# Output projection started on two row tiles before the last merged column, and an expert tile's rows handed on by halves

**Profiler page.** The page is one execution under the profiler, slowest core; times in us unless marked ns, Lnnn a source line. Parts: engine busy times, 40 slices in busy tenths (PEclk is TensorE's granted clock), DMA queues, the critical chain, the costliest instruction groups (busy, mean ns, idle before and its releaser), DMA issues.

```text
span 1152.9 us, 15776 instructions
## 1 busy us (share of the span) xinstructions
PE 1091.3 (95%) x5984; PEld 930.8 (81%) x5985; DVE 711.8 (62%) x1018; ACT 484.0 (42%) x606; POOL 83.5 (7%) x106
## 2 busy tenths in 40 slices
PE   5899999999999998999899989988999999999994
PEld 1688989999999996666789978876888878888871
DVE  5898882621212114466766556677378889898838
ACT  1632122233233323422542120233468888888815
POOL 3000000000000000000002210010001212112030
PEclk9999999999999999999999989889999999999997
DMA  8755622222212252202440062334769999999763
GB/s 344 302 188 214 219 74 73 74 74 73 74 63 84 72 166 73 74 1 80 130 201 1 1 238 90 119 135 167 292 255 369 417 389 404 401 407 431 331 235 149
DMA packets 41199, 215.67 MB, mean 187 GB/s; under 512 B 3489, under 2 KB 18061, under 8 KB 28985
## 3 DMA queue, kind: packets, MB, share of 16 engines
q1 hardware_dynamic: 33385, 188.52, 42.6%
q0 software_dynamic: 4448, 14.88, 3.7%
q10 hardware_dynamic: 3316, 11.58, 2.6%
HBM read 193.41 MB, written 21.55 MB: 186 GB/s over the span
## 4 chain that ended last, share of the span: by engine, by line
PE 82%; DVE 7%; DMA 5%; ACT 3%; issue 1%; SPq 1%; POOL 0%; DVEq 0%; POOLq 0%; ACTq 0%
PE bank L979 22%; PE bank L980 21%; PE bank L981 21%; DMA z<-h_d,a_col 4%; PE bank L970 3%; PE bank L1133 2%; PE bank L1314 2%; DMA z<-x_cols 2%; PE bank L1151 1%; PE bank L1039 1%; PE bank L1153 1%; DVE r L1673 1%; PE bank L1288 1%; DVE r L1670 1%; PE bank L1247 1%
## 5 line engine op out<-in xcount | busy, mean ns | idle before, releaser
L979 PE MATMUL bank<-hT_hi,w_hl 128*128 128x320 f32 x832 | 258.2, 310 | 0.0
L980 PE MATMUL bank<-hT_lo,w_hl 128*128 128x320 f32 x832 | 257.1, 309 | 0.0
L981 PE MATMUL bank<-hT_hi,w_hl 128*128 128x320 f32 x832 | 257.1, 309 | 0.0
L979 PEld LDWEIGHTS bank<-hT_hi,w_hl 128*128 128x128 f32 x832 | 156.2, 188 | 7.1 <-issue 6.9
L980 PEld LDWEIGHTS bank<-hT_lo,w_hl 128*128 128x128 f32 x832 | 156.2, 188 | 0.0
L981 PEld LDWEIGHTS bank<-hT_hi,w_hl 128*128 128x128 f32 x832 | 156.2, 188 | 0.0
L1440 DVE TENSOR_TENSOR w_hl<-r,w_hl 128x1024 fp32r<-128x1024 f32 x52 | 63.6, 1223 | 141.3 <-ACT w_hl L666 141.3
L666 ACT ACTIVATE w_hl<-r 128x1024 fp32r<-128x1024 f32 x52 | 54.7, 1054 | 79.3 <-PE bank L981 79.3
L1854 DVE TENSOR_TENSOR g_hl<-z,g_hl 128x2048 fp32r<-128x2048 f32 x32 | 72.0, 2288 | 20.9 <-ACT g_hl L848 20.9
L705 ACT ACTIVATE z<-bank,cols 128x320 f32 (+1 forms) x52 | 27.4, 528 | 122.7 <-PE bank L981 122.7
L1854 DVE TENSOR_TENSOR d_hl<-z,d_hl 128x2048 fp32r<-128x2048 f32 x30 | 67.4, 2288 | 16.9 <-ACT d_hl L848 16.9
(11 more groups left out here) (353 smaller groups left out, 2035.2 us busy)
## 6 DMA issues: line engine op xcount, KB each, us to landing
z<-w_gate_rows SPq DMA_DIRECT2D x16, 2048.0 KB, 11.2
z<-w_up_rows SPq DMA_DIRECT2D x16, 2048.0 KB, 10.9
z<-w_down_rows SPq DMA_DIRECT2D x16, 2048.0 KB, 10.7
r<-w_in_blocks SPq DMA_DIRECT2D x26, 1024.0 KB, 4.8
z<-w_ada_blocks SPq DMA_DIRECT2D x8, 2048.0 KB, 8.3
y_d<-r ACTq DMA_DIRECT2D x17, 512.0 KB, 10.9
y_d<-zeros SPq DMA_DIRECT2D x1, 4608.0 KB, 19.4
r<-w_ada_blocks SPq DMA_DIRECT2D x4, 1024.0 KB, 8.4
```

Of the source, the lines that this page charges most:

```text
L979: MM(dst, sta(0), mov(0), start=start, stop=False)
L980: MM(dst, sta(0), mov(1), start=False, stop=False)
L981: return MM(dst, sta(1), mov(0), start=False, stop=stop)
```

**Starting point.**

| | before |
|---|---|
| median of 3 runs | 1154.54 us (1153.26 to 1156.0) |
| profiled execution, own time | 1154.91 us |
| its span | 1152.9 us |
| TensorE busy (PE) | 1091.3 us, 95% |
| VectorE busy (DVE) | 711.8 us, 62% |
| ScalarE busy (ACT) | 484.0 us, 42% |
| chain that ended last, by engine | PE 82%, DVE 7%, DMA 5%, ACT 3% |

**Reference program.**

```python
merged = sigmoid(g_a) * y_a + sigmoid(g_b) * y_b          # 640 x 1024
x  = LN(ALPHA * x + gate1 * (merged @ w_out))             # the projection
h2 = x * (1 + scale2) + shift2
probs = softmax(h2 @ w_router + b_router)                 # 16 experts in 4 groups, best group, top 2 in it
for e in range(16):
    a = silu(h2 @ w_gate[e]) * (h2 @ w_up[e])             # 1024 -> 512
    y = y + combine[..., e:e+1] * (a @ w_down[e])         # 512 -> 1024
x  = LN(ALPHA * x + gate2 * y)
```

**Patch.** The first two tiles of the projection sum columns 0 to 6 each, then column 7 each, and the wait for all gated columns moves behind them. In the experts the counters `hg_turned` and `hgT_ready` count halves instead of tiles: ScalarE rounds the first bank as soon as its four transposes are done, VectorE follows it bank by bank, and the gate products wait for the first half ahead of product group 0 and for the second ahead of group 4.

```diff
                 with pool.If(j < last_one + 1):
                     pool.wait_ge(hg_full, 16 * j)
-                    pool.wait_ge(hg_turned, j)
+                    pool.wait_ge(hg_turned, 2 * j)
                     gather(j)
...
             def rows_high(j):
-                act.wait_ge(hg_turned, j + 1)
                 for n in range(2):
+                    act.wait_ge(hg_turned, 2 * j + n + 1)
                     A(hgT_hl[:, 0, n * 512:(n + 1) * 512], bank[2 + n][:, :], ACT.Copy).then_inc(rows_hi, 1)
...
+            def out_part(n, tt, ks):
+                i = n * NT + tt
+                for k in ks:
+                    if tt == 0:
+                        pe.wait_ge(wo_lo_done, n * KT + k + 1)
+                    if i == 0:
+                        pe.wait_ge(merged_lo_done, k + 1)
+                    last = three(bank[OB[i % 4]][:, :], lambda i: (merged_hi, merged_lo)[i][:, k, tt * P:(tt + 1) * P],
+                                 lambda i: (wo_hi, wo_lo)[i][n][:, k, :], k == 0, k == KT - 1)
+                return last
+
+            for tt in range(2):
+                out_part(0, tt, range(KT - 1))
+            for tt in range(2):
+                out_part(0, tt, (KT - 1,)).then_inc(o_mm, 1)
             pe.wait_ge(y_gated, KT)
             pe.wait_ge(misc_loaded, 16 * 10)
             for n in range(2):
-                for tt in range(NT):
+                for tt in range(2 if n == 0 else 0, NT):
                     i = n * NT + tt
                     if i >= 4:
                         pe.wait_ge(o_out, i - 3)
-                    for k in range(KT):
-                        if tt == 0:
-                            pe.wait_ge(wo_lo_done, n * KT + k + 1)
-                        if i == 0:
-                            pe.wait_ge(merged_lo_done, k + 1)
-                        last = three(bank[OB[i % 4]][:, :], ...)
-                    last.then_inc(o_mm, 1)
+                    out_part(n, tt, range(KT)).then_inc(o_mm, 1)
...
                     for k in range(4):
                         last = turn(bank[2 + n][:, k * P:(k + 1) * P], hg[:, (4 * n + k) * P:(4 * n + k + 1) * P])
-                last.then_inc(hg_turned, 1)
+                    last.then_inc(hg_turned, 1)
-            def project(dst, hl, lo, e):
+            def project(dst, hl, lo, e, rows=None):
                 for k in range(KT):
+                    if rows is not None and k % 4 == 0:
+                        pe.wait_ge(hgT_ready, 2 * rows + k // 4 + 1)
                     if k % 4 == 0:
                         pe.wait_ge(lo, 2 * e + k // 4 + 1)
...
             def step(j, e, e_before, last_of_all=False):
-                pe.wait_ge(hgT_ready, j + 1)
                 pe.wait_ge(silu_ready, j)
-                project(bank[0], g_hl, g_lo, e).then_inc(gate_mm, 1)
+                project(bank[0], g_hl, g_lo, e, rows=j).then_inc(gate_mm, 1)
...
             turn_rows(0)
-            pe.wait_ge(hgT_ready, 1)
-            project(bank[0], g_hl, g_lo, 0).then_inc(gate_mm, 1)
+            project(bank[0], g_hl, g_lo, 0, rows=0).then_inc(gate_mm, 1)
...
             def rows_low(j):
                 for n in range(2):
-                    dve.wait_ge(rows_hi, 2 * j + 2)
-                    last = V.tensor_tensor(hgT_hl[:, 1, n * 512:(n + 1) * 512], bank[2 + n][:, :], hgT_hl[:, 0, ...].bitcast(F32), ALU.subtract)
-                last.then_inc(hgT_ready, 1)
+                    dve.wait_ge(rows_hi, 2 * j + n + 1)
+                    V.tensor_tensor(hgT_hl[:, 1, n * 512:(n + 1) * 512], bank[2 + n][:, :], hgT_hl[:, 0, ...].bitcast(F32), ALU.subtract).then_inc(hgT_ready, 1)
```

More of the change, by code:

```diff
@@ L1297, in _ @@
                         pe.wait_ge(o_out, i - 3)
-                    for k in range(KT):
-                        if tt == 0:
-                            pe.wait_ge(wo_lo_done, n * KT + k + 1)
-                        if i == 0:
-                            pe.wait_ge(merged_lo_done, k + 1)
-                        last = three(bank[OB[i % 4]][:, :], lambda i: (merged_hi, merged_lo)[i][:, k, tt * P:(tt + 1) * P],
-                                     lambda i: (wo_hi, wo_lo)[i][n][:, k, :], k == 0, k == KT - 1)
-                    last.then_inc(o_mm, 1)
+                    out_part(n, tt, range(KT)).then_inc(o_mm, 1)
                     if n == 1 and tt >= 2:
@@ L1954, in rows_low @@
                 for n in range(2):
-                    dve.wait_ge(rows_hi, 2 * j + 2)
-                    last = V.tensor_tensor(hgT_hl[:, 1, n * 512:(n + 1) * 512], bank[2 + n][:, :], hgT_hl[:, 0, n * 512:(n + 1) * 512].bitcast(F32), ALU.subtract)
-                last.then_inc(hgT_ready, 1)
+                    dve.wait_ge(rows_hi, 2 * j + n + 1)
+                    V.tensor_tensor(hgT_hl[:, 1, n * 512:(n + 1) * 512], bank[2 + n][:, :], hgT_hl[:, 0, n * 512:(n + 1) * 512].bitcast(F32), ALU.subtract).then_inc(hgT_ready, 1)
             def product(j):
```

**Effect.** New time over old: 0.9937, so faster.

The changed kernel takes 1144.59 us (median of five, 1143.29 to 1149.62) beside 1153.26 us for the kernel before (five, 1151.43 to 1156.0): 8.7 us less, a ratio of 0.9937 with a 95% interval of 0.9909 to 0.9964. Run again on another chip (experiments) it had 0.9954 (0.9936 to 0.9972), about 5 us. Both intervals lie on the faster side; the size is known to within a few microseconds only, since single executions of one kernel spread over some 13 us.

A forecast was written before the change was run, and what follows sets the result against it. TensorE was taken to bound the kernel, busy 95% of the span, waiting on short ScalarE and VectorE chains. 1154.5 - 5.7 (projection) - 1.7 (experts) + 0.5 (extra waits) = 1147.6 us, range 1144.8 to 1152.0.

The forecast's parts named there:

- the extra waits: Gate products of the experts: eighteen more waits cost perhaps 0.5 us in all.
- The projection's term: Projection's start: shorter pause and no slow stretch, 2.75 + 3.0 = 5.7 us saved.
- The pause at the projection: Before the projection: TensorE's wait shrinks from 3.05 to 0.3 us, column 6's low half taking some 0.8 us.
- The slow stretch behind that pause: Projection's first products: half clock, costing about 3.0 us more than full clock, should no longer follow the shortened pause.
- The experts' term: First two expert tiles: only these gain; the second's rounding and subtractions by halves end at 792.7, not 794.40: 1.7 us.
- is lost again: First expert tile: starts about 1 us earlier, but TensorE then waits for the second tile's rows anyway.
- the way to a slower kernel: All 18 expert tiles: each extra wait stalls TensorE by 0.5 us, giving back 9 us, about 1156; slower 0.05.

**Why the prediction was right, and where its terms were off.**

**Main cause.** The changed kernel is faster because pauses of TensorE, and the half-clock products behind them, were cut at two places: at the projection's start (16.89 to 12.75 us from the last `y_a` product to the third output tile) and at the first two expert tiles (26.22 us before, 23.17 after, from the first turning to the second tile's up products). Together that is 7.2 us of the stages, beside a measured 8.7 us (ratio 0.9937, 0.9909 to 0.9964) and 5.2 us (0.9954, 0.9936 to 0.9972) in a second measurement. In the time, only the experts' part is shown by itself (the halves alone, 0.9969, 0.9947 to 0.9991); that the early start adds its 4.1 us is read from the traces, and measured alone it showed no gain. The forecast was 6.9 us less: 5.7 at the projection and 1.7 at the second expert tile, less 0.5 for the extra waits. The projection's term was too large by 1.6 us and the experts', 1.2 with the waits, too small by 1.9; that the sum fits so well is luck. The measured 1144.59 us lies 0.2 us below the forecast range of 1144.8 to 1152.0; the kernel before, at 1153.26 us beside it, also came out below the 1154.5 us that the forecast started from.

**The pause at the projection: right in kind, too large by 1.4 us.** The forecast was that a wait of 3.05 us would shrink to 0.3 us because the low part of column 6 takes some 0.8 us. It took 2.2 us, and TensorE waited 1.73 us. GpSimd's addition for the last column runs at that moment (676.98 to 678.90). With that addition held until the low part was written, the low part took 0.82 us and the wait fell to 0.38 us, so the overlap of the two engines is the cause. The trace of before already had it: in VectorE's timeline the same operation takes 0.81 us where GpSimd rests and 2.19 us where it adds,

```profile
647.63 0.81 DVE L1791 TENSOR_TENSOR merged_lo<-z,merged_hi 128x640 fp32r<-128x640 f32 x1
...
655.59 2.19 DVE L1791 TENSOR_TENSOR merged_lo<-z,merged_hi 128x640 fp32r<-128x640 f32 x1
```

and in GpSimd's:

```profile
644.67 1.95 POOL L610 TENSOR_TENSOR z<-z 128x640 f32<-128x640 f32 x1 [8.53 <-DVE z L1804]
655.15 1.95 POOL L610 TENSOR_TENSOR z<-z 128x640 f32<-128x640 f32 x1 [8.53 <-DVE z L1804]
```

The 3.11 us that the prediction read as two operations of some 0.8 us with room between them were one of about 2.2 and one of 0.8. The Trainium skill (SBUF — State Buffer, "Who interferes with whom") says that a VectorE instruction with two SBUF inputs contends with a GpSimd instruction that reads SBUF; the traces agree, 0.81 against 2.19 us.

**The slow stretch behind that pause: right.** The forecast was that 3.0 us of half clock would go with the pause. In the kernel before with that pause filled by 13 idle products, and the projection still beginning when the last column was ready, the clock stayed at 1.00 and the third output tile came 2.8 us earlier. So the pause, not the loads that ran beside it, brings the half clock there.

**The experts' term: too small, because the clock was left out.** The forecast was that the first tile's gain of 1 us "is lost again" in the wait for the second tile's gather, and that the second tile starts 1.7 us earlier. The first pause fell from 2.50 to 1.44 us, as forecast. The next rows' gather did hold TensorE (0.91 us), but the second tile's start was then set by VectorE, which still runs ten instructions of 128x1024 that scale and shift x, and forms tile 0's product, before it reaches the second tile's remainders. So the second pause fell by 1.0 us, to 1.52, and not by 1.7; from the first turning to the second tile's first gate product it was 1.5 us less. What the prediction left out is the clock: from there to the up products, 24 gate products and four transposes, it took 7.54 us before and 5.96 after, 1.6 us less. In all four traces with the halves no gate product of the second tile is slow, but in two of them seven of the first tile are. Alone the halves measured 0.9969 (0.9947 to 0.9991), about 3 us, where the forecast gave them 1.2.

**Extra waits in every tile.** The forecast was a cost of 0.5 us, with 9 us as the way to a slower kernel. From the second tile's up products to the last tile's `turn_a` it was 293.78 us before, 294.14 and 293.56 in two traces of the changed kernel, and 293.72 with the halves alone: none that can be told from the spread of the traces.

**What the prediction did not see: the early start alone gives nothing that the time shows.** It cuts 4.1 us at its place, yet measured ratios of 1.000 (0.9975 to 1.0026) and 0.9993 (0.9970 to 1.0016); both intervals leave out the 0.9964 that 4.1 us would be. Where it is lost differs in the two traces, each of a single execution. In the first, 2.6 us went between the third output tile and the first turning and 0.8 us up to the second tile's up products. In the second, 5.4 us of gain were left at that point and were lost in later tiles, in part by seven waits for VectorE's remainders (3.9 us together).

One thing is common to these two traces and to one with GpSimd's last addition held as well: TensorE waits 1.1 to 1.4 us for the first gather, then 2.50 us for the rounding, and gate products of the first tile run at half clock, so that from its first gate product to the second tile's it takes 15.92, 17.40 and 17.41 us in place of 15.14. Little is lost by that in all: in the two longest, the second tile's gate products are no longer slow, and from the first turning to the second tile's up products the three take 27.06, 26.93 and 26.95 us against 26.22. With the halves the same way takes 22.98 to 23.34 us, in the kernel with the old start and in that with the early one. So the halves save 3.2 us there beside the old start and 3.7 to 4.0 beside the early one; that they rescue the early start by more than this difference of under 1 us is not shown. The times do not settle it either: both parts together measured 0.9937 and 0.9954, the halves alone 0.9969, and the intervals overlap. The early start with GpSimd's last addition held, experts as before, did measure a gain (0.9961, 0.9934 to 0.9988); why it shows there and not without the held addition stays open.

**To carry to other kernels.**

A short pause of TensorE can cost half-clock products behind it as well as its own length, here 2.8 us behind a pause of 3.05. A gain at one place of a trace is not yet a gain of the kernel: 4.1 us at the projection's start did not show in two measurements of that part alone, so each part of a change needs a measurement of its own, and a single trace does not tell where the average loses it. Before one takes a duration from a row that covers several instructions, look at single instances of it, and at what GpSimd does while VectorE reads two operands. A chain cut into halves gains only until the next engine in order, here VectorE with work queued ahead, becomes the last to arrive.

**What the runs showed of the hardware.**

VectorE's subtraction of two SBUF operands (128x640, fp32) takes 0.81 us alone and 2.19 to 2.20 us when it meets GpSimd's addition; that addition, though it starts first, takes 1.92 to 1.96 us when they meet and 1.57 alone.

Pauses of 2.50 us brought the half clock behind the second expert tile and not behind the first in one and the same trace of the kernel before, so such a cost can't be read off the length of the pause alone. The Trainium skill (TensorE: Matmul & The Clock Gate, "What's actually happening") calls the number of slow products at a kernel's start variable from run to run. The traces show the like in the midst of one: in the five with undivided rows both tiles have a pause of 2.50 us (2.63 once), and behind the first 0, 0, 6, 13 and 13 gate products took 0.6 us or more instead of 0.39, behind the second 8, 8, 7, 0 and 0 (in this order: the kernel before, the same with the pause filled, the early start alone in two measurements, the early start with the held addition).

In 29 executions on one chip the kernel before took 1144.75 to 1158.13 us at mean granted clocks of 0.979 to 0.987, the quickest two at 0.986 and 0.987.
